# Prompt attention with its score and max-pass banks redivided: four and two become three and three, and scores are made two blocks ahead instead of three

## The chip, the cores and the metric

The kernel runs on one core of a Trainium2 chip. The metric is the device time of one execution in microseconds (us). TensorE (PE in the profile) does matmuls and writes them to PSUM, which has eight banks of 128 partitions x 512 fp32 values; ScalarE (ACT), VectorE (DVE) and GpSimd (POOL) do the rest, and SyncE (SP) issues the DMAs. Each engine runs its own list of instructions strictly in order, and semaphores tie the lists together.

## The reference

One step of an encoder layer over 2048 prompt frames, and over 32 new frames with a cache of 2048. Only the prompt's attention matters here. It has 8 heads of 64 channels, is causal, and adds a sum of log forget factors to the logits:

```python
logits = jnp.einsum('bqhd,bkhd->bhqk', qblk, k, preferred_element_type=jnp.float32) * scale
logits = logits + cblk.swapaxes(1, 2)[..., None] - ck_t[:, :, None, :]
mask = k_pos[None, :] <= pblk[:, None]
logits = jnp.where(mask, logits, -jnp.inf)
probs = jax.nn.softmax(logits, axis=-1)
return jnp.einsum('bhqk,bkhd->bqhd', probs.astype(v.dtype), v)
```

Around it stand an input norm, one input projection for all parts, a gated short convolution, gates, two projections that are merged, an output projection and an output norm. The kernel keeps fp32-like precision by splitting an operand in a high and a low part and adding three products.

## The kernel before

The kernel runs as stages: `front` (projection, up to about 1112 us), the prompt's attention (`prompt_attention`, about 1112 to 1557 us), the sample's attention, the merge and the output norm. Only `prompt_attention` is touched.

A head is cut into 40 **blocks**, `steps`: for each of four groups of 512 queries (q = 0 to 3), the key blocks of 128 that it may see, 4q + 4 of them. The last four key blocks of a group lie on the diagonal: they are only 512, 384, 256 and 128 columns wide and get one more small matmul that adds the mask (line 1548). For a block these instructions run:

- **scores** (PE, lines 1545, 1546 and on the diagonal 1548) into one of `RING` = 4 banks `s_bank`;
- **probs** (ACT, lines 1622 and 1623): the same exponential twice out of the bank, once to fp32 (`p`) and once rounded to the matmul's format (`p_hi`);
- **low** (DVE, line 1653): `p_lo` = `p` - `p_hi`;
- **values** (PE, lines 1560 to 1562): three matmuls into an output bank `o_bank`, two of which alternate over the groups. VectorE copies a group's finished output out (`take`, line 1679).

The softmax needs each query's maximum before its head starts. While head h is worked on, a second pass makes the maxima of head h + 1: 40 **units** of at most 512 columns (PE lines 1574 and, on the diagonal, 1577) go to two banks `m_bank`, and VectorE reduces each to one column (`unit`, line 1660). `step_units` hands them out: one, one and two units in turn over blocks 0 to 29, none after. When all 40 are reduced, VectorE makes `neg_max` (`whole_max`, lines 1667 to 1671), PE turns it (`turn`, line 1582, in block 31, into `m_bank[0]`) and ACT copies the rows (line 1629, after block 32's probs).

The order on each engine is written out by hand in `head`. In the round of block `st`, PE does scores(st + LEAD) with LEAD = 3, then the units of `st`, then values(st); the next head's first blocks follow the last ones with no break. VectorE does low(st + 1), then the reductions of the units of `st`. ACT does probs in order of the blocks, with some copies between (`upper`, line 1606). GpSimd scales, gates and splits the output of the head before (lines 1713, 1718, 1722), in blocks 20 to 37 or when its input is there. The waits that hold it together:

```python
pe.wait_ge(p_done, NS * h + st + 1)          # scores: ACT has read the bank
pe.wait_ge(lo_done, NS * h + st + 1)         # values: the low part is there
pe.wait_ge(unit_read, NU * (h - 1) + u + 1)  # a unit: VectorE has read its bank
dve.wait_ge(p_done, NS * h + st + 1 + RING)  # low: both exponentials are there
```

`p_done` and `unit_read` start at 4 and 2, the numbers of banks. The last head has no units. The buffers `p`, `p_hi` and `p_lo` are rings of four as well.

Of the kernel before, what the change touches and what calls it, by code (L numbers as in the profile page):

```python
# [9 lines left out]
ACT = mybir.ActivationFunctionType  # L10
# [23 lines left out]
SCALE = HD ** -0.5  # L34
# [121 lines left out]
NU = len(UNITS)  # L156
# [1217 lines left out]
def prompt_attention(nc, held, s, g_out, lead, causal):  # L1374
    st_ = Stage()
    with ExitStack() as ctx:
        _, pb, sem = tools(nc, ctx, held, "at")
# [5 lines left out]
        RING = 4  # L1383
        p = sb("p", [P, RING, QW], 28672)
        p_hi = sb("p_hi", [P, RING, QW], 30720, F32R)
# [10 lines left out]
        rcp = sb("rcp", [P, NB], 49856)  # L1396
        ks, qs = main[:, :, 0], main[:, :, 1]
        v_hi, v_lo = (main[:, :, 2 + x].rearrange("p a (b c) -> p a b c", c=P) for x in range(2))
        s_bank = [pb(f"s{i}") for i in range(RING)]
        o_bank = [pb(f"o{i}") for i in range(2)]  # L1400
        m_bank = [pb(f"m{i}") for i in range(2)]

        const_in, ones_set = sem("const_in"), sem("ones_set")
        main_in = [sem(f"main_in{i}") for i in range(2)]
# [19 lines left out]
        ends = [steps.index((q, 4 * q + 3)) for q in range(NQ)]  # L1424
        units = [(i, c) for i in range(NB) for c in range(i // 4 + 1)]
        NU = len(units)
        LEAD = 3

        def step_units(st):
            return range(min(NU, st * 4 // 3), min(NU, (st + 1) * 4 // 3))  # L1430
# [99 lines left out]
        def tensor(pe):  # L1530
            def scores(h, b, st):
                q, kb = steps[st]
                d = max(0, kb - 4 * q)
                keys, cols = slice(kb * P, (kb + 1) * P), slice(d * P, QW)
                asked = slice(q * QW + d * P, (q + 1) * QW)
                if st == 0:
                    if h == 1:
                        pe.wait_ge(ones_set, 4)
                    if h:
                        pe.wait_ge(main_in[b], used(h, 2, 96))  # L1540
                        pe.wait_ge(m_in[h % 3], used(h, 3, 32))
                pe.wait_ge(p_done, NS * h + st + 1)
                bank = s_bank[st % RING]
                diagonal = kb >= 4 * q
                pe.matmul(bank[:, cols], ks[:, b, keys], qs[:, b, asked], start=True, stop=False)  # L1545
                last = pe.matmul(bank[:, cols], km[h % 3][:, keys], qm[h % 3][:, asked], start=False, stop=not diagonal)  # L1546
                if diagonal:
                    last = pe.matmul(bank[:, d * P:(d + 1) * P], eye_b[:, :], mask_b[:, :], start=False, stop=True)
                last.then_inc(s_done, 1)

            def values(h, b, st):
                q, kb = steps[st]
                d = max(0, kb - 4 * q)
                cols = slice(d * P, QW)
                if kb == 0:
                    pe.wait_ge(o_read, NQ * h + q + 1)
                pe.wait_ge(lo_done, NS * h + st + 1)
                r = st % RING
                o = o_bank[q % 2][:, cols]
                pe.matmul(o, v_hi[:, b, kb, :], p_hi[:, r, cols], start=(kb == 0), stop=False)  # L1560
                pe.matmul(o, v_hi[:, b, kb, :], p_lo[:, r, cols], start=False, stop=False)  # L1561
                pe.matmul(o, v_lo[:, b, kb, :], p_hi[:, r, cols], start=False, stop=(kb == 4 * q + 3))\  # L1562
                  .then_inc(pv_done, 1)

            def unit(h, b, u, bank):
                i, c = units[u]
                end = min((c + 1) * QW, (i + 1) * P)
                width = end - c * QW
                if u == 0:
                    pe.wait_ge(max_in[h % 3], 48 * (h // 3 + (1 if h % 3 else 0)))  # L1570
                    if h > 1:
                        pe.wait_ge(rows_done, h - 1)
                pe.wait_ge(unit_read, NU * (h - 1) + u + 1)
                last = pe.matmul(bank[:, 0:width], qm[h % 3][0:HD + 2, i * P:(i + 1) * P], km[h % 3][0:HD + 2, c * QW:end],  # L1574
                                 start=True, stop=(c < i // 4))
                if c == i // 4:
                    last = pe.matmul(bank[:, width - P:width], mask_b[:, :], eye_b[:, :], start=False, stop=True)  # L1577
                last.then_inc(unit_done, 1)

            def turn(h):  # L1580
                pe.wait_ge(split, h)
                pe.transpose(m_bank[0][0:2 * NB, 0:P], neg_max[:, :].bitcast(F32), eye[:, :]).then_inc(turned, 1)

            def head(h, b, more=True, ahead=True):
                for st in range(NS):
                    if st + LEAD < NS:
                        scores(h, b, st + LEAD)
                    elif ahead:
                        scores(h + 1, 1 - b, st + LEAD - NS)
                    if more:  # L1590
                        for u in step_units(st):
                            unit(h + 1, 1 - b, u, m_bank[u % 2])
                        if st == TURN:
                            turn(h + 1)
                    values(h, b, st)

            for st in range(LEAD):
                scores(0, 0, st)
            for h in range(H):
                head(h, h % 2, h < H - 1, h < H - 1)  # L1600
# [9 lines left out]
        def scalar(act):  # L1610
            act.sem_inc(p_done, RING)  # L1611
            act.sem_inc(pv_done, RING)
            act.sem_inc(unit_read, 2)
            act.sem_inc(o_read, 2)

            def probs(h, st):
                q, kb = steps[st]
                cols = slice(max(0, kb - 4 * q) * P, QW)
                r = st % RING
                act.wait_ge(s_done, NS * h + st + 1)  # L1620
                act.wait_ge(pv_done, NS * h + st + 1)
                act.activation(p[:, r, cols], s_bank[r][:, cols], ACT.Exp, scale=SCALE)  # L1622
                act.activation(p_hi[:, r, cols], s_bank[r][:, cols], ACT.Exp, scale=SCALE).then_inc(p_done, 1)  # L1623

            def copy_rows(h):
                act.wait_ge(turned, h)
                if h > 1:
                    act.wait_ge(m_in[(h - 1) % 3], used(h - 1, 3, 32))
                act.activation(neg_rows[:, :], m_bank[0][0:2 * NB, 0:P], ACT.Copy).then_inc(rows_done, 1)

            for h in range(H):
                for st in range(NS):
                    probs(h, st)
                    if h < H - 1 and st == TURN + 1:
                        copy_rows(h + 1)
                    if st in FINISH and FINISH[st][1] == 2 and h:
                        upper(act, h - 1, 1 - h % 2, FINISH[st][0])
# [9 lines left out]
        def vector(dve, sam):  # L1647
# [8 lines left out]
            def unit(h, u, bank):  # L1656
                i, c = units[u]
                width = min((c + 1) * QW, (i + 1) * P) - c * QW
                dve.wait_ge(unit_done, NU * (h - 1) + u + 1)
                dve.tensor_reduce(piece_max[:, i, c:c + 1], bank[:, 0:width], AX_X, ALU.max)\  # L1660
                   .then_inc(unit_read, 1)

            def whole_max(h):
                dve.wait_ge(unit_read, NU * h + 2)
                if h > 1:
                    dve.wait_ge(turned, h - 1)
                dve.tensor_reduce(row_max[:, :], piece_max[:, :, :], AX_X, ALU.max).then_inc(maxed, 1)
                dve.wait_ge(maxed, 2 * h - 1)
                dve.tensor_scalar(neg_max[:, 0:NB], row_max[:, :], -1.0, None, ALU.mult).then_inc(maxed, 1)
                dve.wait_ge(maxed, 2 * h)  # L1670
                dve.scalar_tensor_tensor(out=neg_max[:, NB:2 * NB], in0=row_max[:, :], scalar=-1.0,
                                         in1=neg_max[:, 0:NB].bitcast(F32), op0=ALU.mult, op1=ALU.subtract)\
                   .then_inc(split, 1)
# [7 lines left out]
            def head(h, b, more=True):  # L1681
                for st in range(NS):
                    if st + 1 < NS:
                        low(h, st + 1)
                    elif more or not b:
                        low(h + 1, 0)
                    if more:
                        for u in step_units(st):
                            unit(h + 1, u, m_bank[u % 2])
                            if u == NU - 1:  # L1690
                                whole_max(h + 1)
                    if st - 2 in ends[:-1]:
                        take(h, b, ends.index(st - 2))
                    if b and st == 1:
                        take(h - 1, 1 - b, NQ - 1)
                    if st == INVERT and h:
                        invert(dve, h - 1)
                if b:
                    take(h, b, NQ - 1)
# [859 lines left out]
```

## Time and profile before

| | us |
|---|---|
| median of 3 runs | 1993.08 |
| lowest, highest | 1988.78, 1993.47 |
| the profiled execution, its own time | 1992.05 |
| its span (first to last instruction) | 1990.2 |
| the prompt's attention within it | about 1112 to 1557 |

In the profile a line number is a line of the kernel before. "Busy" of a 512-column matmul is about 0.40 us, but the next one can start 0.23 us after it started, since they are pipelined; in the same way full-width operations of VectorE last 0.68 us and start 0.60 us apart. "Idle before" is the time that an engine stood still ahead of an instruction, with the one that released it.

### The profile page before, as it was taken

The numbers are of one execution on the slowest core, as the hardware profiler recorded it, in microseconds if no ns is written. First come the engines' busy times: TensorE is split into PE (matmuls) and PEld (weight loads), VectorE is DVE, ScalarE is ACT, GpSimd is POOL, SyncE is SP. The second block draws the span as 40 slices with busy tenths as digits, with TensorE's granted clock in tenths as the row PEclk, the third lists the DMA queues.
The fourth block names the chain that finished last, engine by engine and source line by source line (L and its number), as shares of the span: only waits on it lengthen the run. The fifth ranks groups of instructions, "written<-read, shape, count | busy, mean of one in ns | idle before, by whom it ended". The sixth has DMA issues, their size and how long they took to land. (4 is left out here: it accounts for less than half of the span.)

```text
span 1990.2 us, 28779 instructions
## 1 busy us (share of the span) xinstructions
PE 1890.5 (95%) x10726; PEld 1729.3 (87%) x10726; DVE 1315.6 (66%) x2115; ACT 846.9 (43%) x1529; POOL 262.2 (13%) x177
## 2 busy tenths in 40 slices
PE   2899998999999999999999899999999899999998
PEld 2899998999999999999999777777777699998886
DVE  7687988855464555544556588899987644555654
ACT  4354545544343334433323576666667710111100
POOL 4000201000020100000000202333223530000111
PEclk9899999999999999999999899999999999999999
DMA  5489898878889886879897815666544598664441
GB/s 181 164 288 331 278 313 299 279 255 270 298 272 312 307 264 223 284 242 327 256 307 238 199 32 105 128 128 123 123 100 133 170 339 273 209 210 150 144 141 69
DMA packets 272750, 435.99 MB, mean 219 GB/s; under 512 B 63236, under 2 KB 139156, under 8 KB 268476
## 3 DMA queue, kind: packets, MB, share of 16 engines
q1 hardware_dynamic: 272612, 434.16, 69.7%
q8 instruction: 86, 1.41, 0.3%
q14 instruction: 52, 0.43, 0.1%
HBM read 285.18 MB, written 148.78 MB: 218 GB/s over the span
## 5 line engine op out<-in xcount | busy, mean ns | idle before, releaser
L750 ACT ACTIVATE fr_wq<-fr_raw 128x512 fp32r<-128x512 f32 x288 | 177.9, 625 | 202.2 <-PE fr_d L617 136.8
L1653 DVE TENSOR_TENSOR at_p_lo<-at_p,at_p_hi 128x512 fp32r<-128x512 f32 (+1 forms) x320 | 228.3, 722 | 42.6 <-ACT at_p_hi L1623 42.0
L1622 ACT ACTIVATE at_p<-at_s 128x512 f32<-128x512 f32 (+1 forms) x320 | 170.6, 533 | 113.3 <-PE at_s L1546 66.7
L615 PE MATMUL fr_a<-fr_xh,fr_wq 128*128 128x348 f32 x576 | 187.7, 326 | 18.9 <-ACT fr_p L846 17.1
L615 PE MATMUL fr_b<-fr_xh,fr_wq 128*128 128x348 f32 x576 | 189.1, 328 | 16.6 <-DVE fr_u L1161 14.7
L1001 DVE TENSOR_TENSOR fr_wq<-fr_raw,fr_wq 128x512 fp32r<-128x512 f32 x288 | 192.6, 683 | 9.4 <-ACT fr_wq L750 5.7
L615 PE MATMUL fr_c<-fr_xh,fr_wq 128*128 128x348 f32 x576 | 186.8, 324 | 2.5 <-DMA fr_wq<-w_mixed 2.5
L616 PE MATMUL fr_a<-fr_xl,fr_wq 128*128 128x348 f32 x576 | 187.0, 325 | 0.0
L617 PE MATMUL fr_b<-fr_xh,fr_wq 128*128 128x348 f32 x576 | 186.5, 324 | 0.0
L617 PE MATMUL fr_a<-fr_xh,fr_wq 128*128 128x348 f32 x576 | 186.4, 324 | 0.0
L616 PE MATMUL fr_b<-fr_xl,fr_wq 128*128 128x348 f32 x576 | 186.1, 323 | 0.0
L616 PE MATMUL fr_c<-fr_xl,fr_wq 128*128 128x348 f32 x576 | 185.3, 322 | 0.0
L617 PE MATMUL fr_c<-fr_xh,fr_wq 128*128 128x348 f32 x576 | 184.9, 321 | 0.0
L1660 DVE TENSOR_REDUCE at_piece_max<-at_m 128x1 f32<-128x512 f32 (+2 forms) x280 | 162.5, 600 | 13.7 <-PE at_m L1577 8.0
L1623 ACT ACTIVATE at_p_hi<-at_s 128x512 fp32r<-128x512 f32 (+1 forms) x320 | 169.6, 530 | 0.0
L1155 DVE TENSOR_TENSOR fr_res<-fr_c,fr_u 128x348 f32<-128x348 f32 x72 | 37.3, 518 | 178.2 <-PE fr_c L617 178.0
L1560 PE MATMUL at_o<-at_p_hi,at_main 128*128 128x512 f32 (+1 forms) x320 | 130.9, 409 | 3.8 <-DVE at_p_lo L1653 3.8
L615 PEld LDWEIGHTS fr_b<-fr_xh,fr_wq 128*128 128x128 f32 x576 | 109.3, 190 | 20.8 <-issue 18.0
L615 PEld LDWEIGHTS fr_a<-fr_xh,fr_wq 128*128 128x128 f32 x576 | 109.3, 190 | 19.5 <-issue 19.4
L1545 PE MATMUL at_s<-at_main 128*128 128x512 f32 (+1 forms) x320 | 118.4, 370 | 5.1 <-ACTq L1611 5.1
L1546 PE MATMUL at_s<-at_qm,at_km 68*128 68x512 f32 (+1 forms) x320 | 117.9, 368 | 0.0
L1561 PE MATMUL at_o<-at_p_lo,at_main 128*128 128x512 f32 (+1 forms) x320 | 117.3, 367 | 0.0
(313 smaller groups left out, 4614.4 us busy)
## 6 DMA issues: line engine op xcount, KB each, us to landing
fr_wq<-w_mixed SPq DMA_DIRECT2D x192, 512.0 KB, 5.7
fr_raw<-w_tiles SPq DMA_DIRECT2D x96, 512.0 KB, 5.6
w_mixed<-fr_wq SPq DMA_DIRECT2D x96, 512.0 KB, 4.6
mg_gates<-merge_gates SPq DMA_DIRECT2D x40, 416.0 KB, 4.5
fr_raw<-w_tiles SPq DMA_DIRECT2D x48, 256.0 KB, 5.4
merge_gates<-fr_res SPq DMA_DIRECT2D x32, 348.0 KB, 6.7
mixed<-mg_mixed SPq DMA_DIRECT2D x40, 208.0 KB, 3.7
ln_h<-h_rows SPq DMA_DIRECT2D x16, 512.0 KB, 3.5
```

What stands on the lines that cost most here:

```text
L615: pe.matmul(to, wh[:, idx, k, :], xh[:, idx, k, :], start=first, stop=False, skip_group_check=skip)
L616: pe.matmul(to, wh[:, idx, k, :], xl[:, idx, k, :], start=False, stop=False, skip_group_check=skip)
L617: last = pe.matmul(to, wl[:, idx, k, :], xh[:, idx, k, :], start=False, stop=end, skip_group_check=skip)
L750: act.activation(wh[:, idx], operand(i, idx), ACT.Copy).then_inc(w_hi[idx], 1)
L1001: dve.tensor_tensor(wl[:, idx], operand(i, idx), wh[:, idx].bitcast(F32), ALU.subtract).then_inc(w_lo[idx], 1)
L1545: pe.matmul(bank[:, cols], ks[:, b, keys], qs[:, b, asked], start=True, stop=False)
L1546: last = pe.matmul(bank[:, cols], km[h % 3][:, keys], qm[h % 3][:, asked], start=False, stop=not diagonal)
L1560: pe.matmul(o, v_hi[:, b, kb, :], p_hi[:, r, cols], start=(kb == 0), stop=False)
L1622: act.activation(p[:, r, cols], s_bank[r][:, cols], ACT.Exp, scale=SCALE)
L1623: act.activation(p_hi[:, r, cols], s_bank[r][:, cols], ACT.Exp, scale=SCALE).then_inc(p_done, 1)
L1653: dve.tensor_tensor(p_lo[:, r, cols], p[:, r, cols], p_hi[:, r, cols].bitcast(F32), ALU.subtract)\
L1660: dve.tensor_reduce(piece_max[:, i, c:c + 1], bank[:, 0:width], AX_X, ALU.max)\
```

## The change

The eight banks are divided anew: three for scores, two for outputs, three for the max pass. Scores are made two blocks ahead. Banks are now numbered by the running count of blocks and of units over all heads, since 40 isn't a multiple of three; `turn` still uses `m_bank[0]`. The rings of `p`, `p_hi` and `p_lo` stay at four, and the wait of scores on `p_done` is one higher to match three banks.

```diff
-        s_bank = [pb(f"s{i}") for i in range(RING)]
+        SB, MB = 3, 3
+        s_bank = [pb(f"s{i}") for i in range(SB)]
         o_bank = [pb(f"o{i}") for i in range(2)]
-        m_bank = [pb(f"m{i}") for i in range(2)]
+        m_bank = [pb(f"m{i}") for i in range(MB)]
...
-        LEAD = 3
+        LEAD = 2
...
-                pe.wait_ge(p_done, NS * h + st + 1)
-                bank = s_bank[st % RING]
+                pe.wait_ge(p_done, NS * h + st + 1 + RING - SB)
+                bank = s_bank[(NS * h + st) % SB]
...
-                            unit(h + 1, 1 - b, u, m_bank[u % 2])
+                            unit(h + 1, 1 - b, u, m_bank[(NU * h + u) % MB])
...
-            act.sem_inc(unit_read, 2)
+            act.sem_inc(unit_read, MB)
...
-                act.activation(p[:, r, cols], s_bank[r][:, cols], ACT.Exp, scale=SCALE)
-                act.activation(p_hi[:, r, cols], s_bank[r][:, cols], ACT.Exp, scale=SCALE).then_inc(p_done, 1)
+                act.activation(p[:, r, cols], s_bank[(NS * h + st) % SB][:, cols], ACT.Exp, scale=SCALE)
+                act.activation(p_hi[:, r, cols], s_bank[(NS * h + st) % SB][:, cols], ACT.Exp, scale=SCALE).then_inc(p_done, 1)
...
-                dve.wait_ge(unit_read, NU * h + 2)
+                dve.wait_ge(unit_read, NU * h + MB)
...
-                            unit(h + 1, u, m_bank[u % 2])
+                            unit(h + 1, u, m_bank[(NU * h + u) % MB])
```

## Rows read from the trace of the kernel before

**Rows 1.** The page, busy time by engine: us, share of the span, instructions.
```profile
PE 1890.5 (95%) x10726; PEld 1729.3 (87%) x10726; DVE 1315.6 (66%) x2115; ACT 846.9 (43%) x1529; POOL 262.2 (13%) x177
```

**Rows 2.** Three stretches: length, busy us of PE, PEld, DVE, ACT, POOL, granted clock.
```profile
1284.80:1298.91 14.11, 14.11 (x78) 11.18 (x78) 12.58 (x27) 9.12 (x22) 0.00 (x0) 1.00 0.01 1
1298.91:1331.66 32.75, 30.90 (x143) 22.70 (x141) 32.64 (x52) 21.57 (x43) 15.90 (x11) 1.00 0.85 178
1331.66:1341.88 10.22, 9.84 (x57) 7.79 (x57) 6.25 (x12) 8.66 (x22) 1.28 (x1) 1.00 0.24 55
```

**Rows 3.** Waits in 1110 to 1557: us in total, times, longest us.
```profile
PEld at_m L1574 <- DVE at_piece_max L1660: 23.7, 39, 1.0
```

**Rows 4.** VectorE's groups of instructions in 1298.91 to 1331.66.
```profile
L1653 DVE TENSOR_TENSOR at_p_lo<-at_p,at_p_hi 128x512 fp32r<-128x512 f32 (+3 forms) x20 | 17.5, 876 | 0.0
L1660 DVE TENSOR_REDUCE at_piece_max<-at_m 128x1 f32<-128x512 f32 (+3 forms) x27 | 16.1, 618 | 0.2 <-PE at_m L1574 0.2
```

**Rows 5.** Line 1653 in 1110 to 1140, before GpSimd works: duration ns least/median/most.
```profile
L1653 DVE TENSOR_TENSOR at_p_lo<-at_p,at_p_hi x18: 281/678/691, 1115.2 to 1139.8; 128x512 fp32r<-128x512 f32 x12, 128x384 fp32r<-128x384 f32 x2, 128x256 fp32r<-128x256 f32 x2, 128x128 fp32r<-128x128 f32 x2
```

**Rows 6.** The chain that ended last, 1327 to 1345: start us, us, what.
```profile
1331.66 0.61 DVE at_p_lo L1653
```

**Rows 7.** Timeline, end of a head and start of the next: start us, us, what.
```profile
1338.82 0.40 PE L1545 MATMUL at_s<-at_main 128*128 128x512 f32 x1
...
1339.93 0.34 PE L1545 MATMUL at_s<-at_main 128*128 128x384 f32 x1
...
1340.68 0.69 DVE L1653 TENSOR_TENSOR at_p_lo<-at_p,at_p_hi 128x512 fp32r<-128x512 f32 x1 [1.65 <-ACT at_p_hi L1623]
...
1341.88 0.48 PE L1560 MATMUL at_o<-at_p_hi,at_main 128*128 128x512 f32 x1
```

**Rows 8.** Timeline around block 36 of that head (low part: VectorE alone).
```profile
1334.30 0.39 PE L1545 MATMUL at_s<-at_main 128*128 128x512 f32 x1
...
1335.58 0.34 PE L1545 MATMUL at_s<-at_main 128*128 128x384 f32 x1
...
1336.69 0.92 DVE L1653 TENSOR_TENSOR at_p_lo<-at_p,at_p_hi 128x512 fp32r<-128x512 f32 x1 [0.78 <-ACT at_p_hi L1623]
...
1338.03 0.49 PE L1560 MATMUL at_o<-at_p_hi,at_main 128*128 128x512 f32 x1
```

**Rows 9.** Timeline around block 12 of that head.
```profile
1296.80 0.40 PE L1545 MATMUL at_s<-at_main 128*128 128x512 f32 x1
...
1297.95 0.59 ACT L1623 ACTIVATE at_p_hi<-at_s 128x512 fp32r<-128x512 f32 x1
...
1298.02 0.39 PE L1545 MATMUL at_s<-at_main 128*128 128x512 f32 x1
...
1299.52 0.68 DVE L1653 TENSOR_TENSOR at_p_lo<-at_p,at_p_hi 128x512 fp32r<-128x512 f32 x1
```

**Rows 10.** Timeline of the last head around block 4.
```profile
1512.94 0.40 PE L1545 MATMUL at_s<-at_main 128*128 128x512 f32 x1
...
1513.93 0.40 PE L1545 MATMUL at_s<-at_main 128*128 128x512 f32 x1
...
1514.72 0.69 DVE L1653 TENSOR_TENSOR at_p_lo<-at_p,at_p_hi 128x512 fp32r<-128x512 f32 x1 [1.01 <-ACT at_p_hi L1623]
...
1516.03 0.40 PE L1560 MATMUL at_o<-at_p_hi,at_main 128*128 128x512 f32 x1
```

**Rows 11.** Timeline of the last head around block 17.
```profile
1526.20 0.39 PE L1545 MATMUL at_s<-at_main 128*128 128x512 f32 x1
...
1527.36 0.39 PE L1545 MATMUL at_s<-at_main 128*128 128x512 f32 x1
1527.38 1.43 POOL L1713 TENSOR_TENSOR at_y<-at_y,at_rcp_all 64x512 f32<-64x512 f32 x1 [19.83 <-DMA at_rcp_all<-rcps]
...
1527.98 1.38 DVE L1653 TENSOR_TENSOR at_p_lo<-at_p,at_p_hi 128x512 fp32r<-128x512 f32 x1 [0.31 <-ACT at_p_hi L1623]
```

**Rows 12.** The chain that ended last, last head: start us, us, what.
```profile
1541.07 7.90 DVE at_p_lo L1653 x5
```

## The prediction

> **What bounds the kernel now.** I read the page's busy times first: PE is busy 95% of the span [rows 1]. That alone says "PE", but busy time overlaps its own pipeline, so the stage has to be read by itself. I then followed the chain that ended last through one head and cut the head's period where the chain changes engine (14.11 + 32.75 + 10.22 = 57.1 us, [rows 2]). It runs through VectorE from 1298.91 (a reduction in the round of block 10) to 1331.66, the low part of block 31, and then through PE until the next head's block 10 [rows 6]. The stretches bear this out [rows 2]: in the 32.75 us of what I call the loaded stretch VectorE is busy 32.64, so it has nothing left to give; in the 14.11 us before it and in the 10.22 us after it PE is busy for 14.11 and 9.84. The granted clock is 1.00 in all three. GpSimd is busy 15.90 us in the loaded stretch. There VectorE's low parts take 876 ns on average [rows 4], against a median of 678 before GpSimd works [rows 5].
>
> So two limits take turns within each head, 32.75 us by VectorE and 14.11 + 10.22 = 24.3 by PE. PE does wait for max banks: 23.7 us of weight loads in seven heads stood behind a reduction [rows 3]. This is where a reader may go wrong, for these waits fall where VectorE is the late one.
>
> **The third max bank.** It removes no instruction and no wait of VectorE. PE may now be three units ahead of VectorE and not two, so it waits less in the loaded stretch. But VectorE's idle time there is 0.2 us before reductions and 0.0 before low parts [rows 4], and at the stretch's end PE needs the low part of block 31 and, for `turn`, the maximum of all 40 units, which no bank makes earlier. PE only waits at another place. Bounds: the gain can't be below nothing, as the wait is only loosened; it is at most the 23.7 us of [rows 3] if each of them was on the path. The nearest row is VectorE's idle 0.2 per head, 1.4 in seven; I take half, -0.7 us.
>
> **The third bank instead of the fourth for scores.** Scores of block n must find block n - 3 read. On PE they stand behind values(n - 3), which waited for that block's low part, made from the same reading. The new wait is always met already: 0. The exponentials, the rings and the number of instructions are the same: 0 too.
>
> **Scores two blocks ahead.** This is the part with a price. From the start of scores(n) to the end of low(n) there is a chain over PE, ACT and VectorE, and values(n) waits for its end. In PE's list scores(n) now stand where scores(n + 1) stood, so the chain starts later by the gap between the two, and values(n) doesn't. Where values(n) had less slack than that, PE stands still. I went through the 40 blocks of a head so, from each block's own four times; these are the places where something is missing.
>
> Block 0 of a head. Scores start at 1338.82, low ends at 1340.68 + 0.69 = 1341.37, so the chain takes 2.55; values start at 1341.88 [rows 7]. The next scores start at 1339.93. From there the chain ends at 1339.93 + 2.55 = 1342.48: PE is 0.60 late. The blocks before it are narrow, so two rounds of PE are short there. The chain of these stretches is PE's, so the delay counts: 7 heads follow another one, 7 x 0.6 = 4.2.
>
> Block 36, the last full-width one. Scores 1334.30, next scores 1335.58, low ends at 1336.69 + 0.92 = 1337.61, values 1338.03 [rows 8]. Moved by 1.28 the chain would end 0.86 late. But 0.92 - 0.69 [rows 7] = 0.23 of it was waiting for GpSimd's operation, and 3.31 - 2.55 - 0.23 = 0.53 more than block 0's chain was a queue on ACT that has mostly passed a round later. Between 0.86 - 0.76 = 0.10 and 0.86 I take 0.3, nearer to the low end since ACT's queue is the larger part: 7 x 0.3 = 2.1.
>
> Block 12, where VectorE becomes the limit. The exponential ended at 1297.95 + 0.59 = 1298.54, low started at 1299.52: VectorE was 0.98 behind. The scores move by 1298.02 - 1296.80 = 1.22 [rows 9], so VectorE now idles 0.24, in its own critical stretch: 7 x 0.24 = 1.7. In the other blocks of the loaded stretch VectorE is further behind (the same difference is about 1.2 at block 13, 2 to 3.5 where GpSimd works), which covers the later start with 0 to 1.5 to spare.
>
> The last head has no reductions, so PE is the limit in nearly all of it, with rounds of 1.16 us [rows 11]. Block 4: the chain takes 1514.72 + 0.69 - 1512.94 = 2.47; from 1513.93 it ends at 1516.40, and values stood at 1516.03 [rows 10]: 0.37 late. Block 12 comes after narrow blocks in the same way: 0.37. At block 17 GpSimd starts and low parts take 1.38 in place of 0.69; low was started straight after its exponential ("0.31 <-ACT"). From there values wait for low parts, so the later start, 1527.36 - 1526.20 = 1.16, is paid in full [rows 11]. At block 24 it happens again. From it VectorE is on the chain until 1541.07 + 7.90 = 1548.97 [rows 12], but GpSimd's fixed amount of work gets ahead of a later VectorE and holds it up less: of 0 to 1.0 I take the middle, 0.5. Blocks 36 to 39 are as above, 0.4, and as the last scores are now one round closer to the end, 0.2. Sum of the last head: 0.37 + 0.37 + 1.16 + 0.5 + 0.4 + 0.2 = 3.0.
>
> Start of head 0: one score pair fewer ahead of the first values; nothing either way.
>
> **Sum.** 4.2 + 2.1 + 1.7 + 3.0 - 0.7 = 10.3 us, all on the path, since the sample's attention starts behind the last block. Against the profiled execution's own 1992.05 that gives 2002.4. The median of the runs is 1.0 above that execution, so I forecast 2003.4, said as 2003.
>
> **The rivals.** *The loaded stretch is no longer full.* For: at blocks 12 to 16 VectorE's lag behind ACT hardly covers the later scores, and a low part held up by GpSimd now delays the scores three blocks on. Against: a third max bank lets PE send these scores earlier. If in every head two to four such places cost 0.24 to 0.5 more, that is 1 to 2 us x 7, and 2010 to 2018.
>
> *Other collisions, no change.* GpSimd's 1.43 us operation beside a low part of 1.38 [rows 11], and 876 against 678 ns [rows 4, 5], say that the two get in each other's way: 20 low parts x 0.2 = 4 us a head, 24 in the six heads that have both. All starts shift, so some collisions may go. If a third of them did, -8 leaves +2: about 1995. As many may come, which joins this to the case above.
>
> The Trainium skill's page "SBUF — State Buffer", section "Who interferes with whom", says that a DVE instruction with two SBUF inputs contends with a GpSimd instruction that reads SBUF, and that a reduction never does. The trace agrees in kind: low parts are longer beside GpSimd's work, reductions are 618 ns on average in the same stretch. By that rule a collision costs up to the rest of GpSimd's operation and hangs on who starts first, which is why shifts of a few tenths of a us can redraw them; the rule gives no time by itself.
>
> *Faster.* The third max bank does work: a PE that is a unit further ahead at the end of the loaded stretch carries the lead into its own. What speaks for it is the 23.7 us of [rows 3]; against it, `turn` and block 31 make PE meet VectorE there. It decides from the point where more than 11.0 + 6 = 17 us of these come back; with 20 back it would be 1984.
>
> *The change does not do what it says* can be left out: each of its waits is on a count of blocks or units that the same engines make.
>
> **How the numbers follow.** The forecast with its own range of 1998 to 2009: 0.53. The unsaturated stretch, 2010 to 2018: 0.16. Other collisions or stalls that are covered after all, within 0.3% (about what a measurement can tell from no change, 6 us): 0.23. Faster: 0.08. The forecast's lower edge lies within 6 us of before, but hardly: same 0.24, slower 0.68, faster 0.08. The range leaves out the faster case and the far end of the unsaturated one: 1993 to 2013.
>
> **What would show it.** In the profile after: values of block 0 wait for a low part about 0.6 us in each head; a short wait of VectorE for ACT at block 12; PE's weight loads behind reductions fall well below 23.7 us while waits behind low parts rise; the head's period goes from about 57.0 to about 58.1; low parts in the loaded stretch keep about 876 ns. The prediction is wrong if the periods shrink, if block 0's wait is missing, or if the low parts' mean moves by over 100 ns.

## The result, and the profile after

The changed kernel takes 2004.91 us in the median of five runs (2001.65 to 2005.10), the kernel before 1993.08 beside it. The ratio is 1.0061, with a 95% interval of 1.0045 to 1.0077: slower by about 12 us, or 0.6%, with 1 outside the interval. The profiled execution has a span of 2003.3 us, 13.1 more than before's.

The page's busy times, in the order of [rows 1]:

```profile
PE 1898.8 (95%) x10726; PEld 1733.2 (87%) x10726; DVE 1314.1 (66%) x2115; ACT 851.7 (43%) x1529; POOL 262.9 (13%) x177
```

The instructions are the same in number, and no share moved. From the first scores to the last values the attention takes 1570.23 - 1114.68 = 455.55 us, before 1556.38 - 1112.56 = 443.82: 11.7 of the 13.1 us. The rest is in stages that did not change. Within the attention PE stands idle for 21.6 us in place of 14.3, and its busy time is 4.6 us longer, in part since its clock falls twice (below).

The same three stretches of the same head as in [rows 2]: PE's stretch up to round 10, VectorE's loaded stretch, and PE's stretch to block 0 of the next head. Columns as there.

```profile
1290.65:1304.62 13.97, 13.97 (x77) 11.14 (x78) 13.03 (x28) 8.50 (x21) 0.00 (x0) 1.00 0.01 1
1304.62:1337.29 32.67, 30.64 (x143) 22.22 (x141) 32.37 (x52) 22.78 (x45) 16.04 (x11) 1.00 0.85 178
1337.29:1348.45 11.16, 10.38 (x55) 8.03 (x56) 6.21 (x11) 8.68 (x21) 1.29 (x1) 1.00 0.22 50
```

The loaded stretch is as long as before (32.67 against 32.75), and VectorE is nearly as full (busy 32.37 us, before 32.64). The third stretch grew from 10.22 to 11.16 us, and PE is idle 0.78 of it in place of 0.38. That is where most of the price is paid. What PE waits for, in the attention (answers to [rows 3]):

```profile
PEld at_o L1561 <- DVE at_p_lo L1654: 24.3, 57, 1.1
PEld at_m L1583 <- DVE at_neg_max L1672: 11.2, 7, 1.8
PE at_o L1561 <- DVE at_p_lo L1654: 10.8, 32, 0.7
PE at_m L1583 <- DVE at_neg_max L1672: 8.3, 6, 1.4
```

The 23.7 us of weight loads behind reductions have vanished from the list. In their place stand waits for low parts, and waits of up to 1.8 us at `turn` (line 1583). PE did not stand less: it stood elsewhere, and in all somewhat more.

Block 0 of the next head, which answers to [rows 7]:

```profile
1345.77 0.39 PE L1546 MATMUL at_s<-at_main 128*128 128x512 f32 x1
...
1346.71 0.34 PE L1546 MATMUL at_s<-at_main 128*128 128x384 f32 x1
...
1347.62 0.69 DVE L1654 TENSOR_TENSOR at_p_lo<-at_p,at_p_hi 128x512 fp32r<-128x512 f32 x1 [1.46 <-ACT at_p_hi L1624]
...
1348.45 0.47 PE L1561 MATMUL at_o<-at_p_hi,at_main 128*128 128x512 f32 x1 [0.27 <-DVE at_p_lo L1654]
```

The chain from scores to low part takes 1347.62 + 0.69 - 1345.77 = 2.54 us, before 2.55. Values now wait for it. Block 36, which answers to [rows 8], waits too, here with its weight load (PEld):

```profile
1344.14 0.19 PEld L1561 LDWEIGHTS at_o<-at_p_hi,at_main 128*128 128x128 f32 x1 [0.28 <-DVE at_p_lo L1654]
1344.14 0.50 PE L1561 MATMUL at_o<-at_p_hi,at_main 128*128 128x512 f32 x1
```

and at block 12 ([rows 9]) VectorE waits for ACT, where it was 0.98 us late before:

```profile
1305.50 0.69 DVE L1654 TENSOR_TENSOR at_p_lo<-at_p,at_p_hi 128x512 fp32r<-128x512 f32 x1 [0.19 <-ACT at_p_hi L1624]
```

**What nobody had forecast** shows in two of the seven turns. The timeline of head 1 (start us, us, engine, what; in brackets the wait before it and what ended it):

```profile
1218.52 0.39 PE L1547 MATMUL at_s<-at_qm,at_km 68*128 68x512 f32 x1
...
1218.96 1.25 POOL L1719 TENSOR_TENSOR at_y<-at_y,at_zb 64x512 f32<-64x512 f32 x1
1219.13 1.12 DVE L1672 SCALAR_TENSOR_TENSOR at_neg_max<-at_row_max,at_neg_max 128x16 fp32r<-128x16 f32 x1
...
1220.31 0.28 PE L1583 MATMUL at_m<-at_eye,at_neg_max 128*32 128x128 f32 x1 [1.39 <-DVE at_neg_max L1672]
...
1221.97 0.63 PE L1546 MATMUL at_s<-at_main 128*128 128x512 f32 x1
```

and the busy times of the two stretches around it, columns as in [rows 2], the granted clock third from the end:

```profile
1217.90:1221.40 3.50, 1.79 (x8) 1.04 (x7) 3.40 (x7) 1.76 (x5) 2.31 (x2) 1.00 0.61 131
1221.40:1224.80 3.40, 3.40 (x10) 2.64 (x9) 1.36 (x3) 1.54 (x3) 0.00 (x0) 0.50 0.52 123
```

PE was busy 1.79 of the 3.5 us around turn. About 1 us behind the start of turn the granted clock is 0.50, which is 1.2 GHz in place of 2.4, for 3.4 us, and a 512-column matmul takes 0.63 us in place of 0.39. It happens again in head 5, and both heads are 1.5 us longer than their neighbours in just this stretch: 3.1 us together.

### The profile page after: what moved, and what is told of

The parts are those of the page before. It is cut to its first block, busy times and chain, and to the rows that moved or that the text cites. A ratio compares the mean times of both kernels' runs of the same rounds, so it can differ in the third digit from the quotient of the medians.

```text
span 2003.3 us, 28779 instructions
## 1 busy us (share of the span) xinstructions
PE 1898.8 (95%) x10726; PEld 1733.2 (87%) x10726; DVE 1314.1 (66%) x2115; ACT 851.7 (43%) x1529; POOL 262.9 (13%) x177
## 4 chain that ended last, share of the span: by engine, by line
PE 67%; DVE 18%; DMA 5%; issue 3%; ACT 2%; POOL 2%; SPq 2%; POOLq 0%; DVEq 0%; ACTq 0%
DVE at_p_lo L1654 6%; DVE at_piece_max L1661 4%; PE fr_b L615 4%; PE fr_b L616 4%; PE fr_b L617 4%; PE fr_c L615 4%; PE fr_c L616 4%; PE fr_a L616 4%; PE fr_c L617 4%; PE fr_a L615 4%; PE fr_a L617 4%; PE ln_b L2378 3%; PE ln_b L2377 3%; PE ln_b L2376 3%; PE at_o L1561 2%
## 5 line engine op out<-in xcount | busy, mean ns | idle before, releaser
L1654 DVE TENSOR_TENSOR at_p_lo<-at_p,at_p_hi 128x512 fp32r<-128x512 f32 (+1 forms) x320 | 225.6, 710 | 61.1 <-ACT at_p_hi L1624 59.3
L615 PE MATMUL fr_a<-fr_xh,fr_wq 128*128 128x348 f32 x576 | 187.7, 326 | 18.9 <-ACT fr_p L846 17.1
L1001 DVE TENSOR_TENSOR fr_wq<-fr_raw,fr_wq 128x512 fp32r<-128x512 f32 x288 | 193.0, 684 | 10.2 <-ACT fr_wq L750 6.4
L1561 PE MATMUL at_o<-at_p_hi,at_main 128*128 128x512 f32 (+1 forms) x320 | 134.8, 421 | 12.8 <-DVE at_p_lo L1654 10.8
L1563 PE MATMUL at_o<-at_p_hi,at_main 128*128 128x512 f32 (+1 forms) x320 | 118.3, 370 | 0.0
```

What stands on the lines that cost most here:

```text
L615: pe.matmul(to, wh[:, idx, k, :], xh[:, idx, k, :], start=first, stop=False, skip_group_check=skip)
L1001: dve.tensor_tensor(wl[:, idx], operand(i, idx), wh[:, idx].bitcast(F32), ALU.subtract).then_inc(w_lo[idx], 1)
L1654: dve.tensor_tensor(p_lo[:, r, cols], p[:, r, cols], p_hi[:, r, cols].bitcast(F32), ALU.subtract)\
```

## The experiments

All runs are timed against the kernel before on the same chip. They come from three chips, on which the kernel before took 1990.40, 1991.21 and 1991.34 us, so ratios compare better than times do. "Attention" is the time from the first scores to the last values in each run's own profile; a head's period is from its first values to the next head's. "Again" is a second trace of the same kernel. At the stage's start the granted clock is low for 10.2 us in most traces. It is low for 17.1 us in three (the second of "after" and both of "2 ahead, 4 and 2"), which costs 3.6 us more, and for 6.8 us in one ("3 ahead, 3 and 3, late turn").

| kernel | ratio to before, interval | attention, us | a middle head's period, us |
|---|---|---|---|
| before (3 ahead, banks 4 and 2) | 1 | 443.8 | 56.6 to 57.1 |
| after (2 ahead, 3 and 3) | 1.0061 (1.0045 to 1.0077) | 455.6, again 457.4 | 57.3 to 57.8, with a fall of the clock 59 |
| 2 ahead, 4 and 2 | 1.0074 (1.0061 to 1.0087) | 458.4, again 458.4 | 57.9 to 58.3 |
| 3 ahead, 3 and 3 | 0.9984 (0.9973 to 0.9996) | 438.3 | 55.9 to 56.1 |
| 3 ahead outside the loaded stretch | 0.9987 (0.9978 to 0.9996) | 440.3 | 55.9 to 56.7 |
| 3 ahead inside it | 1.0047 (1.0034 to 1.0060) | 448.6 | 56.8 to 57.1 |
| before, late turn | 0.9984 (0.9975 to 0.9993) | 440.9 | 55.9 to 56.6 |
| after, late turn | 1.0033 (1.0022 to 1.0043) | 448.0 | 56.8 to 57.2 |
| 3 ahead, 3 and 3, late turn | 0.9973 (0.9961 to 0.9986) | 437.0 | 55.8 to 56.0 |
| before, light GpSimd | 0.9859 (0.9838 to 0.9880) | 418.5 | 53.3 |
| after, light GpSimd | 0.9928 (0.9910 to 0.9946) | 431.1 | 54.5 |
| 3 ahead, 3 and 3, light GpSimd | 0.9863 (0.9848 to 0.9878) | 417.3 | 53.1 |

**Two ahead with four and two banks.** The lead alone.

```diff
-        SB, MB = 3, 3
+        SB, MB = 4, 2
```

> The kernel before with scores two blocks ahead, but its four banks for scores and two for the max pass. Theory 1 (the later scores are the price): PE's waits for low parts at blocks 36 and 0 and those of the last head stay as in the changed kernel, so the attention takes some 8.5 us longer than before (444 to about 452.5); with two max banks PE can't run ahead into turn, so PE's wait at turn is about 0.4 us a head as before and not 1.8, and the granted clock doesn't fall inside the stage. Total 2001 to 2003, ratio about 1.004 to 1.005. Rival 2 (the redivided banks are the price, not the lead): within 0.1% of 1993. Rival 3 (the third max bank earned something that the lead took back, the 0.24 us at block 12 above all): the loaded stretch grows by 0.2 us or more a head and the total is at or above the changed kernel's 2005.

Measured 2004.80 beside 1990.40, ratio 1.0074. The lead is the price, and rival 2 falls. Theory 1 was wrong in two points. The total is not below the changed kernel's but at or above it, as rival 3 had it, though the intervals overlap. The traces say the same: without the low clock at the stage's start and at turn the attention takes 454.8 us here and 452.4 in the changed kernel. And PE stood at turn for up to 1.5 us (8.8 us of weight loads in six turns), not 0.4. VectorE's groups in a loaded stretch of this kernel (1303.10 to 1336.3, columns as in [rows 4]):

```profile
L1654 DVE TENSOR_TENSOR at_p_lo<-at_p,at_p_hi 128x512 fp32r<-128x512 f32 (+3 forms) x20 | 16.5, 823 | 0.4 <-ACT at_p_hi L1624 0.4
L1661 DVE TENSOR_REDUCE at_piece_max<-at_m 128x1 f32<-128x512 f32 (+3 forms) x27 | 16.2, 619 | 0.8 <-PE at_m L1575 0.8
```

and of the changed kernel (1304.62 to 1337.29):

```profile
L1654 DVE TENSOR_TENSOR at_p_lo<-at_p,at_p_hi 128x512 fp32r<-128x512 f32 (+3 forms) x20 | 17.1, 853 | 0.2 <-ACT at_p_hi L1624 0.2
L1661 DVE TENSOR_REDUCE at_piece_max<-at_m 128x1 f32<-128x512 f32 (+3 forms) x27 | 16.2, 620 | 0.2 <-PE at_m L1575 0.2
```

With scores two ahead, a full VectorE starts to idle: 1.2 us with two max banks, 0.4 with three, 0.2 before. So the third max bank has a value at this lead, as a repair of what the shorter lead breaks. What it is worth in time stays mixed with meetings of VectorE and GpSimd (below): the low parts moved as well, from 823 to 853 ns, and no run has two ahead with four and two banks and a light GpSimd.

**Three ahead with three and three banks.** The other half of the change alone.

```diff
-        LEAD = 2
+        LEAD = 3
```

> The changed kernel with scores three blocks ahead again, in its three banks. Scores of block n+3 now wait for the exponentials of block n, and values of block n, behind them on PE, wait for its low part, which is later, so the new wait should cost at most the 0.3 us by which scores would have started earlier. Theory 1 (the lead is the price): the waits for low parts at blocks 36, 0 and in the last head go, 1993 to 1997, plus up to 3 us if the granted clock falls at turn as in the changed kernel, for PE is still a max unit further ahead. Rival 2 (three score banks are the price): it stays at 2003 to 2006. Rival 3 (the third max bank earns time once scores are early): below 1990.

Measured 1986.77 beside 1990.40, ratio 0.9984. Rival 2 falls: three banks for scores are enough for a lead of three. The time is below the range of theory 1 and in that of rival 3, by which the third max bank earns it, so the gain has to be explained. It is 3 to 4 us by the medians and 5.5 in the attention of the two traces, and where it comes from is seen in VectorE's last operations of a loaded stretch. Before (start us, us; the first line is GpSimd's):

```profile
1330.14 1.28 POOL L1718 TENSOR_TENSOR at_y<-at_y,at_zb 64x512 f32<-64x512 f32 x1
1330.20 0.22 DVE L1667 TENSOR_REDUCE at_row_max<-at_piece_max 128x16 f32<-128x64 f32 x1
1330.46 1.00 DVE L1669 TENSOR_SCALAR at_neg_max<-at_row_max 128x16 fp32r<-128x16 f32 x1
1331.49 0.17 DVE L1671 SCALAR_TENSOR_TENSOR at_neg_max<-at_row_max,at_neg_max 128x16 fp32r<-128x16 f32 x1
```

and with three and three banks, three ahead:

```profile
1328.28 0.22 DVE L1668 TENSOR_REDUCE at_row_max<-at_piece_max 128x16 f32<-128x64 f32 x1
1328.54 0.17 DVE L1670 TENSOR_SCALAR at_neg_max<-at_row_max 128x16 fp32r<-128x16 f32 x1
1328.75 0.18 DVE L1672 SCALAR_TENSOR_TENSOR at_neg_max<-at_row_max,at_neg_max 128x16 fp32r<-128x16 f32 x1
```

An operation on 16 columns takes 0.17 us, or 1.00 where it starts beside one of GpSimd's: it ends at 1331.46, GpSimd's at 1331.42. In this kernel it misses it, in all heads, where before it was long in six of them: 6 x 0.83 = 5.0 of the 5.5 us. The changed kernel has such a long one in six heads too, of 1.12 to 1.14 us. The low parts moved by 0.02 on average (856 against 876 ns), and VectorE's idle time in the stretch not at all (0.2).

**GpSimd made light.** To see whether that is all of it, and whether the price of the lead is made of such meetings too. GpSimd scales and gates only 8 of 512 columns; the other columns of the output stay unscaled and ungated.

```diff
-            pool.tensor_tensor(at, at, rcp_all[:, q * QW:(q + 1) * QW], ALU.mult)
+            pool.tensor_tensor(at[:, 0:8], at[:, 0:8], rcp_all[:, q * QW:q * QW + 8], ALU.mult)
```

and the same in `gate`. Before, made light:

> The kernel before, with GpSimd's scaling and gating of the attention's output done for 8 of 512 columns (the other columns stay unscaled and ungated; the split into high and low parts is whole), in all eight heads. It takes some two thirds of GpSimd's work beside the low parts away. Theory: in the loaded stretches of the six heads from the second to the seventh the low parts lose most of their extra 3.9 us a head, of which two thirds were beside scaling and gating; the last head gains too (its low parts carry 10.0 us extra, some of it hidden by PE). Total about 1970 to 1980 in the attention alone, and up to 8 us less again behind it, where GpSimd's scaling and gating of the last head stand on the chain. Rival (the low parts are long for another reason): no change of their mean duration.

1963.89 beside 1991.21, ratio 0.9859. A loaded stretch of it, 1294.88 to 1323.7:

```profile
L1654 DVE TENSOR_TENSOR at_p_lo<-at_p,at_p_hi 128x512 fp32r<-128x512 f32 (+3 forms) x20 | 13.9, 693 | 0.0
```

876 ns became 693, and a middle head is 3.6 us shorter. The rival falls. The theory had the kind right and the size too low: its 1970 to 1980 left some 11 to 23 us to the attention, which became 25.4 us shorter. That is the cost of GpSimd's scaling and gating beside VectorE, the six long operations on 16 columns among them. The changed kernel, made light:

> The changed kernel with the same light GpSimd work. This is to be read against the other light kernel. Theory: the price of the later scores at blocks 36 and 0 (0.77 us a head) and of block 12 (0.2 us of VectorE's idle time) has nothing to do with GpSimd and stays, 6 to 7 us over the heads; the last head pays about 1.0 to 1.8 us for blocks 4, 8, 12 and its end, and no longer the 1.2 to 1.5 us at block 16, where its low parts became long. Sum 7.5 to 9 us above the light kernel of before. Rival (much of the changed kernel's price is a less lucky meeting with GpSimd): 4 us or less above it.

1976.35, ratio 0.9928: 12.5 us above the light kernel of before, where 7.5 to 9 were expected, and the rival (4 or less) falls clearly. Of the 12.6 us in the attention, 3.3 are the last head, 7.5 the six middle heads (1.2 each, 0.83 of it behind block 31) and 1.9 head 0. Of head 0's, 1.0 lies in its first ten blocks and is mostly not the lead's: the granted clock is 0.50 for 6.7 us behind the first values here and for 4.0 in the other light kernel. Nor are the light kernels free of meetings, since the split is whole. In six heads an operation on 16 columns is long again here, and in the light kernel of before never:

```profile
1323.84 1.28 POOL L1723 TENSOR_TENSOR at_y_lo<-at_y,at_y_hi 64x512 fp32r<-64x512 f32 x1 [3.04 <-ACT at_y_hi L1607]
1324.47 0.68 DVE L1670 TENSOR_SCALAR at_neg_max<-at_row_max 128x16 fp32r<-128x16 f32 x1
```

That is 3.1 us over the heads. Against it the low parts of a loaded stretch are shorter (644 against 693 ns, 1.0 us a head), and VectorE idles more before its low parts and reductions (1.4 against 0.5 us). So what the later scores cost behind block 31 and in the last head, some 8 us, needs no GpSimd; the rest of the 12.6 stays mixed. Three and three banks, three ahead, made light:

> Three banks each, three ahead, GpSimd's scaling and gating again for 8 of 512 columns. Read against the light kernel of before (four and two banks, 1963.9 beside 1991.2, ratio 0.9859). Theory (at this lead a third max bank gives VectorE nothing; the 3.2 us that it gained came from meeting GpSimd elsewhere): within 1.5 us of that kernel, 0.985 to 0.987. Rival (PE's lead of one more unit is worth something by itself): 2.5 us or more below it.

1961.81, ratio 0.9863, against 0.9859 for the light kernel of before. The theory holds, within intervals of some 3 to 4 us. The traces are finer, for neither has a long operation on 16 columns, and the low parts take 692 and 693 ns: the attention is 1.1 us shorter with the third max bank, 0.17 in each middle head. So at a lead of three the bank is worth about 1 us, and most of the 5.5 us was a luckier meeting.

**Turn a block later, and VectorE's whole maximum behind block 31's low part.**

```diff
-        TURN = 31
+        TURN = 32
...
-                            if u == NU - 1:
-                                whole_max(h + 1)
+                        if st == 30:
+                            whole_max(h + 1)
```

On the kernel before:

> The kernel before (four and two banks, three ahead) with turn in block 32 in place of 31 and VectorE's whole maximum behind the low part of block 31 in place of ahead of it. Theory: block 31's low part and the turn are where PE meets VectorE at the end of each loaded stretch; PE stood there 0.39 + 0.45 us and lost a preload of weights, and VectorE's three small operations of about 1.9 us before that low part leave the path. So each head but the last becomes shorter by 0.8 to 1.9 us, total 1980 to 1988. Rival (PE only meets the next low part or ACT's copied rows instead, since ACT makes no exponential while it waits for turn): 1990 to 1994.

1987.60 beside 1990.40, ratio 0.9984. A gain, but 2.8 us and not the 5 to 13 expected. PE meets VectorE a block later: the third stretch grew by 0.45 us and gave back half of what the loaded stretch lost (0.7 to 1.2). On the changed kernel:

> The changed kernel with the same shift of turn and of the whole maximum. Theory (the third max bank makes PE reach turn sooner and stand there in one piece, 1.8 us, after which the granted clock fell to 0.5 for 3.41 us in two of seven heads): the wait at turn goes below 1 us, no fall of the clock within the stage, and a gain of 6 to 13 us against the changed kernel, 1992 to 1999. Rival (the falls of the clock have to do with something else in the stage): they come again in some heads, 1997 to 2003.

1996.07, ratio 1.0033, so 5.5 us better than the changed kernel by the two ratios, just short of the 6 that the theory wanted at least. In the attention it is 7.5 us, of which 3.1 are the two falls of the clock. The weight load at turn waits 0.4 us at most, and after the stage's start the granted clock doesn't fall within the stage.

**A second trace of the changed kernel, and of the first experiment.**

> The changed kernel once more, for a second trace. In the first the granted clock fell to 0.5 for 3.41 us at turn in two of seven heads, after PE had stood still for 1.8 us. If it belongs to that wait, it falls at some turns again and nowhere else in the heads; if it was chance, it is not there or elsewhere.

One execution of it took 2003.77 us. The clock falls once within the heads, 0.6 us behind the start of turn in head 6, after a wait of the same length, and nowhere else. Its timeline, and the busy times around it, as for head 1:

```profile
1510.49 0.28 PE L1583 MATMUL at_m<-at_eye,at_neg_max 128*32 128x128 f32 x1 [1.41 <-DVE at_neg_max L1672]
```

```profile
1508.00:1511.10 3.10, 1.38 (x7) 0.66 (x5) 3.00 (x7) 1.34 (x4) 2.40 (x2) 0.99 0.01 3
1511.10:1514.50 3.40, 3.40 (x8) 2.72 (x9) 1.23 (x2) 1.81 (x4) 0.00 (x0) 0.50 0.26 61
```

The wait of about 1.4 us is there in all turns but the first of each trace. So in two traces 3 of 12 such waits are followed by a fall, and no other place in the heads. In four other traces (both of two ahead with four and two banks, and the two of three ahead in a part of the rounds) PE waits 0.9 to 1.1 us at turn, 24 times, and the clock never falls behind it. That the fall belongs to the long wait at turn is well supported; which turns are struck stays open.

> The same kernel as the first of the four (two ahead, four and two banks), for one more trace. Its first trace had the granted clock at 0.5 for 17.1 us at the start of the attention, where the other traces have 10.24. If the arrangement causes it, it is there again and head 0's period is 59.2; if it is chance, the period is about 55.8. In both cases no fall of the clock at any turn.

2006.57 us in one execution. The stage's start has the low clock for 17.1 us again, head 0's period is 59.3, and no turn has a fall. That looked like a property of two ahead with four and two banks, but the second trace of the changed kernel has it as well (17.1 us, 59.1), and its first had not. It is 3.6 us that come and go at the start of the stage; why is open.

**Three ahead in one part of the rounds only.** Each round makes scores up to its own lead:

```diff
+                return 2 if 12 <= st < 31 and h < H - 1 else 3
...
-                    if st + LEAD < NS:
-                        scores(h, b, st + LEAD)
-                    elif ahead:
-                        scores(h + 1, 1 - b, st + LEAD - NS)
+                    while made[0] <= min(NS * h + st + lead_of(h, st), NS * H - 1):
+                        g, t = divmod(made[0], NS)
+                        scores(g, g % 2, t)
+                        made[0] += 1
```

> Three banks each. Scores are two blocks ahead only in rounds 12 to 30, the loaded stretch, of the first seven heads, and three ahead in rounds 0 to 11 and 31 to 39 and in the whole last head. Theory (the price of the later scores is paid where PE is the limit, not where VectorE is): the waits at blocks 36 and 0 and those of the last head go, about 1.0 us a head and 3.3, and it comes to within 0.1% of the kernel with three ahead throughout (1986.8 beside 1990.4): 1984 to 1990. Rival (the loaded stretch needs the lead too, since VectorE then idles up to 0.7 us more there): 1992 to 1997.

1989.01 beside 1991.34, ratio 0.9987: as the kernel with three ahead throughout. Its attention is 2.0 us longer, and the operation on 16 columns is long again in six heads (1.13 to 1.16 us). In the mirror image the two parts change places:

> The mirror of the former: three banks each, three ahead only in rounds 12 to 30 of the first seven heads, two ahead elsewhere. Theory: nothing of the price goes, except the 0.2 us of VectorE's idle time in the loaded stretch: 2001 to 2005. Rival: a third or more of the 12 to 15 us comes back, below 1999.

1999.87, ratio 1.0047, between the theory's range and the rival's. The lead outside the loaded stretch is worth 0.0074 (1.0061 to 0.9987), some 15 us, with the falls of the clock among it; the lead inside 0.0014, which is not clear of noise, as the two intervals overlap. In the attention itself the mirror is 7.0 us shorter than the changed kernel: 3.1 are the two falls that it lacks, and the loaded stretches are about 0.7 us shorter. There line 1677's operation on 16 columns takes 174 ns in all heads, in the changed kernel (line 1672) 1123 in six. That is again a meeting with GpSimd, and at 0.95 us a head it is as large as what the loaded stretches gained.

**The best of them together.** Three and three banks, three ahead, late turn.

> Three banks each, scores three blocks ahead, and turn in block 32 with VectorE's whole maximum behind the low part of block 31. Theory: the two gains (3.2 us of three and three at this lead, 2.8 us of the late turn) add for the larger part, since one came from VectorE's stretch before block 31 and the other from its end: ratio to before 0.996 to 0.9975, 1982 to 1986 where before is 1990.4. Rival (both gains are only other meetings of VectorE with GpSimd): anywhere between 0.996 and 1.000, and the low parts' extra time a head moves by more than 0.5 us.

1984.96 beside 1991.21, ratio 0.9973 (0.9961 to 0.9986). It beats both kernels, the changed one by some 17 us. The ratio is in the theory's range, but that the gains add is hardly shown: the interval overlaps that of the kernel without the late turn, and the attention is 1.2 us shorter, where the late turn alone gave 3.0. Of these, 0.5 us are in the six middle heads and 0.7 in head 0, where the granted clock is low for 3.1 us behind the first values and not for 3.9. The low parts take as long as without it.

## Why the prediction was right, point by point

The forecast was 2003, measured were 2004.91; each step against the traces. The signs that it named came too: a wait at block 0, a short one of VectorE at block 12, 853 ns for the low parts. A head's period, forecast at 58.1 us, is 57.6 on average without the falls of the clock.

**What bounds the kernel** held: the two kinds of stretch and the nearly full VectorE are there in the trace after. What it did not see is that 0.83 us of each full stretch was the meeting of one small operation with GpSimd; the change only moved it to the next operation.

**Blocks 0 and 36.** Forecast 0.6 and 0.3 us a head. From values(31) to the next head's values(0) a head now takes 10.51 us in place of 9.56, 0.95 more. 0.18 of it is order: a 512-wide score block stands there in place of a 128-wide one, and is given back in the next ten blocks (13.76 against 13.95). The other 0.77 is waiting: 0.31 up to values(36) and 0.46 at block 0. Good to 0.15. The step was to take each block's own chain from the trace and move its start.

**Block 12.** Forecast 0.24 us of VectorE's idle time; 0.19 is in the row. It was not added to the end, though: the low parts met GpSimd a little less (853 against 876 ns, 0.46 us over 20) and the loaded stretch kept its length. So the 1.7 us of the sum did not come, and that the shorter low parts made up for it is luck.

**The last head.** Forecast 3.0, measured 47.56 - 44.23 = 3.3. Block 4 cost 0.5, block 12 0.5 and block 8, which I had at nothing, 0.2. Where GpSimd begins I had 1.16, and from block 16 to 19 1.6 were lost, since GpSimd now meets block 16's low part already:

```profile
1541.35 0.50 PE L1561 MATMUL at_o<-at_p_hi,at_main 128*128 128x512 f32 x1 [0.70 <-DVE at_p_lo L1654]
```

Block 24, held at 0.5, cost nothing in the end (2.5 us late at block 23, 2.5 at block 31): GpSimd's fixed work got ahead, as the low bound had it. Behind block 31 PE lost 0.8, where the sum had 0.6.

**The third max bank.** Forecast -0.7, with the argument that VectorE has nothing to give. The argument is right at a lead of three, as the light kernels show (0.9863 and 0.9859, and 1.1 us in the attention). At a lead of two it isn't, since there VectorE does idle. I had bounded it by VectorE's idle time of before, and not of the kernel that it would be part of. With it a middle head is 0.4 us shorter and VectorE idles 0.8 us less in a loaded stretch; it hides a part of a loss that I had not put in the sum either. How much of the 0.4 is the bank and how much a meeting is not shown.

**What was missing** is what a wait in one piece does. I wrote that PE "only waits at another place", and gave that no price. At turn the wait is 1.8 us long, and in two of seven heads the clock falls behind it: 3.1 us. The Trainium skill, in "TensorE: Matmul & The Clock Gate", section "Part 1: The HAM clock gate", ties the fast clock to a PE that is kept busy; head 1's rows above agree (1.79 us busy of 3.5, then 0.50), the four other turns of that trace with the same wait do not show it. Without the falls the heads lost 8.6 us where the sum had 10.3; with them it is 11.7. So the close hit of the total rests on two misses of opposite sign, about 2 and 3 us, the second of which comes and goes by run. That the total came within 2 us of the forecast is luck in part; that the change loses about 9 us without the clock, and where, is not.

**The rivals.** That the loaded stretch is no longer full was half true: VectorE idles more, 0.4 us in place of 0.2, but the stretch is no longer than before. Other collisions did happen, in the experiments more than in the change. And "faster" is refuted by the result; even at a lead of three, the light kernels leave the third max bank about 1 us.

## What to carry to other kernels

Price a shorter lead block by block: take the chain from producer to consumer out of the trace, move its start by one round, and see where the consumer was not that late; narrow blocks and stretches where the producer's engine is the limit are where it shows. A wait that vanishes from a list while its engine is not the late one comes back at the next place where the two must meet, and in one long piece it may be followed by a stretch of low clock as well. And before a difference of some tenths of a per cent is credited to buffers, look whether small operations of two engines only met differently: lightening one of the two tells, if the traces of the light kernels are looked through for meetings that are left. Look too whether the granted clock was low equally long in the traces that are compared.

## What the runs showed of the hardware

A VectorE operation on 128 x 16 fp32 in SBUF takes 0.17 us, and longer when it starts beside a GpSimd `tensor_tensor`: 1.00 to 1.19 us beside one of 1.25 to 1.29 us that has just begun, 0.68 where half of it was left. It then ends within 0.05 us of GpSimd's end (1331.46 and 1331.42, 1337.28 and 1337.24, 1325.15 and 1325.12). In six heads that is 5 us, as much as the whole effect that a bank seemed to have. In the kernel before GpSimd's scaling and gating cost the attention 25 us in all. The granted clock fell to 0.50 for 3.4 us behind 3 of 12 waits of about 1.4 us at turn, and behind none of 24 of 0.9 to 1.1 us. At the start of the stage it was low for 10.2 us in most traces, for 17.1 in three and for 6.8 in one; two traces of one kernel had 10.2 and 17.1.
